# Hybrid decoder step: convolutions two tiles earlier, output-gate half tiles cut into pieces and the last tile moved beside the samples

## The chip, the cores and the metric

One Trainium2 chip (trn2), one core. The metric is the device time of one execution in microseconds; the runs of the kernel before are 3398.91, 3405.59 and 3402.51 us, median 3402.51.

## The reference

One inference step of two layers over 528 prompt tokens (16 learned and 512 given) and 8 samples of one token, 1024 channels. Each layer is an FFN, a mixer and a second FFN, each followed by a layer norm. The mixer projects x into the parts of two branches and of their gates. What this case touches is the first branch, an mLSTM with 4 heads of 128 channels:

```python
def prompt_mixer(parts, p, pos):
    cq, ckv, kr, qk, v, o, ig, fg, ga, gb = parts
    qk_c, conv_state = causal_conv(qk, ...)          # 4 taps
    q, k, vv, igh, lf = mlstm_inputs(qk_c, v, ig, fg)   # silu(qk_c), log_sigmoid(fg)
    carry, h_meta = mlstm_chunk(state0, ...)
    carry, h_rest = lax.scan(mlstm_chunk, carry, ...)
    y_a = mlstm_out(h, o, p)                         # head norm(h) * sigmoid(o), @ w_pa
```

`mlstm_chunk` computes, in a chunk of positions, decayed q·k scores times v plus the decayed state times q, divides by a stabilised denominator, and carries the state C, n, m on. The samples do the same for one token each, from their own states C (4 x 128 x 128 per sample). The output gate o is x @ w_in[:, o] + b, 512 channels.

## The kernel before

The layout is channels on partitions, 536 tokens along the free axis (528 of the prompt, 8 samples), in two halves of 268. Every wide matrix product is made of three fp32r products: weights and activations are split into an upper part (w_hi, x_hi) and the rest (w_lo, x_lo), and w_hi·x_hi, w_hi·x_lo and w_lo·x_hi are added in PSUM. A weight block is 128 x 1024 values in one of four slots. SyncE loads it (L382), ScalarE copies it to w_hi (`hi`, L1198), DVE takes the difference (`lo`, L1553), TensorE multiplies (`product`, L639) and frees the slot with `w_used`. Blocks are numbered in the order of use; `hi` and `lo` of block k + 4 stand beside the product of block k.

The order of work is written out by hand for each engine, with semaphores between them; nothing plans it. In the stage at hand, each layer, it is:

1. The line products. After the six tiles of the in-projection come 12 tiles `t_` (q and k: 0 to 7, v: 8 to 11). For each, ScalarE (L1275 ff.) makes `hi` of the block four on, waits for the product and copies it out of PSUM with the bias (L1282); from `t_ == 5` on it also applies the silu of the convolution of tile `t_ - 5` (`conv_out_silu`, L1255), and the eighth follows the loop. DVE (L1904 ff.) makes `lo`, at `t_ == 2` the gate scans (`gate_scans`), at 4 to 11 the convolution of tile `t_ - 4` (`conv`, L1669 and L1671), and at 11 that of the samples (L1678 to L1687). Then come the silu of the samples (L1287), a table load (L1191) and three exponentials of the gate rows (L1292 to L1294).
2. `mlstm` on TensorE (L723). It turns v for each of the six chunks of 88 positions and the samples (L729, seven banks), and the convolution state (L735); ScalarE copies these (L1301, L1304), and each copy counts `turned_read`. After the fourth copy TensorE computes half tile (0, 0) of the output gate, `gate_part(0, 0, 0, KT)`, 24 products of 268 columns (L747) into bank 3. After the last copy it does the inputs of chunk 0.
3. The chunks. `chunk_in(c)` gives the decay matrix with products of 4 contraction rows (L762, L764) and a mask (L765), the scores q·k (L768), k turned (L770) and the end-of-chunk weights spread over partitions (L779, again 4 rows). For each chunk c, TensorE spreads the second row of weights (L779), does `chunk_in(c + 1)`, 12 products of a half tile, waits for the chunk before (`ch_done`), does the denominator (L799), the state update (L801), the values (L803, L806) and again the denominator (L807), and then the other 12 products. ScalarE and DVE scale, invert and apply (L1331 to L1335, L1711 to L1721), and `gate_out` on ScalarE (L1310) copies the finished half tile out of bank 3. The next half tile may begin only after that copy: `gate_part` waits for `proj_read` when its `first` is 0. The eight half tiles are thus (0,0) before the chunks, (0,1) after the inputs of chunk 0, and one in each of the six chunks.
4. The samples. After a few small products (L813 to L820) TensorE loops over the eight samples: v spread over the partitions (L826, L827), `keep_warm(1, 12, 256)`, which is 12 bf16 products of 256 columns whose result nobody reads (L667), and the readout of the sample before (L832, eight products of one column). DVE updates the state (L1732, L1734, L1736) and makes `lo` of the four blocks of the next stage after samples 1, 3, 5 and 7; ScalarE makes their `hi`, then the sigmoids of the output gate (L1349) between two table loads.
5. The head norm (L841, L848) follows, and then the latent attention (L857 first).

Lines that say what a sentence can't:

```python
                pe.wait_ge(turned_read, l * 9 + 4)
                gate_part(0, 0, 0, KT)
...
                    if c + 1 < NCH:
                        chunk_in(c + 1)
                    gate_part(1 + c // 2, c % 2, 0, KT // 2)
...
                    gate_part(1 + c // 2, c % 2, KT // 2, KT)
```

Of the kernel before, what the change touches and what calls it, by code (L numbers as in the profile page):

```python
# [33 lines left out]
P = 128  # L34
# [13 lines left out]
KT = D_MODEL // P  # L48
# [12 lines left out]
PROJ = 6 + 3 * HA + 2 * HA  # L61
# [47 lines left out]
def hybrid_decoder_program(nc, A, O):  # L109
    ctx = ExitStack()  # L110
    with ctx:
# [511 lines left out]
        def _(pe):  # L623
# [99 lines left out]
            def mlstm(l):  # L723

                pe.wait_ge(proj_read, l * PROJ + 18 + 4)
# [12 lines left out]
                def gate_part(t_, half, first, last):  # L738

                    k = B_QK + 3 * HA + t_  # L740
                    if first == 0:
                        if half == 0:
                            ready(l, k)
                        pe.wait_ge(proj_read, l * PROJ + 18 + 2 * t_ + half + 4)
                    for kt in range(first, last):
                        for n, (w, part) in enumerate(THREE):
                            ins = mm(ps[:, 3, 0:HT], w[:, k % SLOTS, kt * P:(kt + 1) * P], XX[part][:, kt, half * HT:(half + 1) * HT],  # L747
                                     start=kt == 0 and n == 0, stop=kt == KT - 1 and n == 2)
                    if last == KT:
                        ins.then_inc(w_used if half else tile_made, 1)  # L750

                pe.wait_ge(turned_read, l * 9 + 4)
                gate_part(0, 0, 0, KT)
# [4 lines left out]
                def chunk_in(c):  # L758
# [6 lines left out]
                    mm(ps[0:CH, 0, 0:HA * CH], ident_b[:, :], mask_b[:, :].unsqueeze(1).to_broadcast([CH, HA, CH]), start=False, stop=True).then_inc(ch_in, 1)  # L765

# [20 lines left out]
                gate_part(0, 1, 0, KT)  # L787
                for c in range(NCH):
# [5 lines left out]
                    if c + 1 < NCH:  # L794
                        chunk_in(c + 1)
                    gate_part(1 + c // 2, c % 2, 0, KT // 2)
# [11 lines left out]
                    gate_part(1 + c // 2, c % 2, KT // 2, KT)  # L808
# [11 lines left out]
                turn(ps[0:DEC * HA, 3, 0:P], n_bh[:, :, :], ident[:, :]).then_inc(n_den, 1)  # L820
                for b in range(DEC + 1):
                    if b < DEC:
                        if b >= 2:
                            pe.wait_ge(c_new, l * DEC + b - 1)
                        row_b = ident_r[:, b:b + 1].to_broadcast([DEC, P])
                        mm(ps[:, 5 + b % 2, :], row_b, v_hi[:, :, :], start=True, stop=False)  # L826
                        mm(ps[:, 5 + b % 2, :], row_b, v_lo[:, :, :], start=False, stop=True).then_inc(c_vb, 1)  # L827
                        keep_warm(1, 12, 256)
# [354 lines left out]
        def _(act):  # L1183
# [73 lines left out]
            def in_projection(l):  # L1257
# [17 lines left out]
                for t_ in range(3 * HA):  # L1275
                    if t_ == 5:
                        tables(SILU)
# [5 lines left out]
                    if t_ >= 5:  # L1283
                        conv_out_silu(l, t_ - 5)
                conv_out_silu(l, 7)
# [4 lines left out]
            def mlstm(l):  # L1290
# [31 lines left out]

                gate_out(0, 0)
                chunk_act(0)
                gate_out(0, 1)
                for c in range(NCH):
# [9 lines left out]
                    gate_out(1 + c // 2, c % 2)  # L1336
# [7 lines left out]
                f(n_rows[:, :], ps[0:DEC * HA, 3, 0:P], ACT.Copy).then_inc(n_rows_made, 1)  # L1344
                for j in range(4):
                    hi(l, B_PAIR + j)
                tables(SIGMOID)
# [197 lines left out]
        def _(dve):  # L1545
# [143 lines left out]
            def mlstm(l):  # L1689
# [39 lines left out]
                for b in range(DEC):  # L1729
# [8 lines left out]
                    if b % 2:  # L1738
                        lo(l, B_PAIR + b // 2)
# [159 lines left out]
            with dve.Fori(0, DEPTH) as l:  # L1899
# [4 lines left out]
                for t_ in range(3 * HA):  # L1904
                    lo(l, B_QK + t_ + 4)
                    if t_ == 2:
                        gate_scans(l)
                        dve.wait_ge(pre_zeroed, l + 1)
                    if 4 <= t_ < 12:
                        conv(l, t_ - 4)  # L1910
                    if t_ == 11:
                        conv_samples(l)
# [78 lines left out]
```

## Time and profile before

| | us |
|---|---|
| median of 3 runs | 3402.51 (3398.91 to 3405.59) |
| profiled execution, its own time | 3390.82 |
| its span | 3389.2 |
| TensorE busy | 3202.9 |
| DVE busy | 1357.8 |
| ScalarE busy | 1071.0 |
| mean granted clock of TensorE | 0.967 |

The profile is of one execution. Engines are PE (TensorE products), PEld (its weight loads, beside PE), DVE (VectorE), ACT (ScalarE), POOL and SP (SyncE). The granted clock is the share of full speed that TensorE was given in a stretch: 1.00 is 2.4 GHz and 0.50 is 1.2 GHz. Times of rows are microseconds from the start of the span. The chain of waits is followed back from the last instruction: each piece is the work, or the wait, that the next one had to have. In the timelines the brackets give the idle time of the engine before the instruction and who ended it. An fp32 product appears as two instructions, an fp32r product as one. The stage above runs from 556.6 us to 711.7 us in layer 0 and from 2225.5 us to 2380.8 us in layer 1.

### The profile page before, as it was taken

To read this page: it belongs to the slowest core of one execution; us is meant where nothing else is said; L and a number is where in the kernel's file an instruction comes from. 1 tells how busy PE (TensorE), PEld (TensorE's weight loads), DVE (VectorE), ACT (ScalarE), POOL (GpSimd) and SP (SyncE) were. 2 spreads that over 40 slices of the span, in tenths; PEclk is the share of its full clock that TensorE was granted. 3 is DMA by queue.
4 is the path that set the end of the run, shared out by engine and by line. 5 is a ranking of instruction groups with operands and counts; after the bars stand their busy time and mean duration, and the time that the engine had idled before them with its cause. 6 is when DMAs were issued, how large, how long until landed. Compare 5 with 4: busy or idle time off the path is not lost.

```text
span 3389.2 us, 68441 instructions
## 1 busy us (share of the span) xinstructions
PE 3202.9 (95%) x27738; PEld 3007.9 (89%) x27738; DVE 1357.8 (40%) x1874; ACT 1071.0 (32%) x1585; POOL 133.6 (4%) x168
## 2 busy tenths in 40 slices
PE   8999999989998999999999999999899999999997
PEld 7999988867777989999999998988677789899996
DVE  3333345366333453333433334434653334533334
ACT  3222233244343323222232222332534433322223
POOL 0000000000330000000000000000013200000000
PEclk9999999799998999999999999988999989999999
DMA  5232221021552332222233222301035323223321
GB/s 134 87 90 83 82 73 49 7 59 55 204 221 56 87 93 69 87 86 85 60 101 92 86 82 61 95 23 47 23 116 221 147 75 100 62 87 88 88 86 55
DMA packets 443329, 296.56 MB, mean 88 GB/s; under 512 B 24327, under 2 KB 430571, under 8 KB 434985
## 3 DMA queue, kind: packets, MB, share of 16 engines
q1 hardware_dynamic: 430265, 217.05, 22.9%
q0 software_dynamic: 12928, 77.64, 6.1%
q8 instruction: 92, 1.51, 0.2%
q14 instruction: 44, 0.36, 0.0%
HBM read 286.44 MB, written 8.34 MB: 87 GB/s over the span
## 4 chain that ended last, share of the span: by engine, by line
PE 88%; DVE 5%; ACT 3%; issue 2%; DMA 0%; ACTq 0%; DVEq 0%; SPq 0%
PE ps L639 65%; PE ps L998 3%; PE ps L1013 2%; PE ps L747 2%; PE ps L1034 2%; PE ps L679 1%; PE ps L944 1%; DVE x_lo L1605 1%; PE ps L667 1%; PE ps L779 1%; PE ps L1016 1%; PE ps L935 1%; PE ps L922 1%; ACT prob L1418 1%; PE ps L1050 1%
## 5 line engine op out<-in xcount | busy, mean ns | idle before, releaser
L1553 DVE TENSOR_TENSOR w_lo<-w_raw,w_hi 128x1024 fp32r<-128x1024 f32 x436 | 533.5, 1225 | 1006.7 <-ACT w_hi L1198 1001.1
L639 PE MATMUL ps<-x_hi,w_hi 128*128 128x268 f32 x3904 | 814.1, 290 | 25.9 <-DVE x_lo L1605 17.6
L1198 ACT ACTIVATE w_hi<-w_raw 128x1024 fp32r<-128x1024 f32 x436 | 460.1, 1057 | 1170.6 <-PE ps L639 1158.7
L639 PE MATMUL ps<-x_lo,w_hi 128*128 128x268 f32 x3904 | 804.7, 288 | 0.0
L639 PE MATMUL ps<-x_hi,w_lo 128*128 128x268 f32 x3904 | 803.3, 287 | 0.0
L639 PEld LDWEIGHTS ps<-x_hi,w_hi 128*128 128x128 f32 x3904 | 612.9, 190 | 34.1 <-DVE x_lo L1605 24.5
L639 PEld LDWEIGHTS ps<-x_lo,w_hi 128*128 128x128 f32 x3904 | 615.4, 190 | 0.0
L639 PEld LDWEIGHTS ps<-x_hi,w_lo 128*128 128x128 f32 x3904 | 611.9, 189 | 0.0
L639 PE MATMUL ps<-h_hi,w_hi 128*128 128x268 f32 x1408 | 289.8, 288 | 5.0 <-issue 2.9
L639 PE MATMUL ps<-h_hi,w_lo 128*128 128x268 f32 x1408 | 290.9, 288 | 0.0
L639 PE MATMUL ps<-h_lo,w_hi 128*128 128x268 f32 x1408 | 289.4, 287 | 0.0
L639 PEld LDWEIGHTS ps<-h_hi,w_hi 128*128 128x128 f32 x1408 | 221.3, 189 | 5.7 <-issue 5.7
L639 PEld LDWEIGHTS ps<-h_hi,w_lo 128*128 128x128 f32 x1408 | 221.2, 190 | 0.0
L639 PEld LDWEIGHTS ps<-h_lo,w_hi 128*128 128x128 f32 x1408 | 220.7, 189 | 0.0
L1238 ACT ACTIVATE tmp<-ps 128x536 f32<-128x536 f32 x88 | 54.4, 618 | 376.6 <-PE ps L639 376.6
L1614 DVE TENSOR_TENSOR tmp<-tmp,ps 128x536 f32<-128x536 f32 x88 | 62.7, 713 | 256.2 <-PE ps L639 256.2
L1859 DVE COPY ckv_t<-ps 128x512 f32<-128x512 f32 x128 | 88.5, 691 | 176.6 <-PE ps L998 176.6
L1013 PE MATMUL ps<-ckv_t,q_cur 128*32 128x128 f32 x2048 | 82.5, 278 | 11.9 <-ACT ckv_t L1447 6.6
L1447 ACT ACTIVATE ckv_t<-ps 128x512 f32<-128x512 f32 x128 | 73.1, 599 | 58.3 <-PE ps L998 58.3
L1013 PEld LDWEIGHTS ps<-ckv_t,q_cur 128*32 128x32 f32 x2048 | 49.1, 109 | 37.8 <-issue 29.5
L1578 DVE SCALAR_TENSOR_TENSOR res<-ps,res 128x536 f32 x48 | 34.4, 717 | 110.2 <-PE ps L639 110.2
L667 PE MATMUL ps<-ones 128*128 128x256 bf16 x584 | 73.7, 279 | 0.0
(376 smaller groups left out, 3914.1 us busy)
## 6 DMA issues: line engine op xcount, KB each, us to landing
w_raw<-in_ffn_up SPq DMA_DIRECT2D x180, 512.0 KB, 3.8
w_raw<-in_w_in SPq DMA_DIRECT2D x72, 512.0 KB, 3.9
w_raw<-in_ffn_down SPq DMA_DIRECT2D x64, 512.0 KB, 3.8
w_raw<-in_ffn_down SPq DMA_DIRECT2D x32, 384.0 KB, 3.4
w_raw<-in_w_o SPq DMA_DIRECT2D x16, 512.0 KB, 3.8
c_smp<-in_state_C SPq DMA_DIRECT2D x16, 256.0 KB, 3.0
out_new_C_sample<-c_smp SPq DMA_DIRECT2D x16, 256.0 KB, 2.4
w_raw<-in_w_pa SPq DMA_DIRECT2D x16, 256.0 KB, 2.8
```

What stands on the lines that cost most here:

```text
L639: ins = mm(ps[0:m, 2 * p + half, 0:HT], w[:, s, off + t_ * m:off + t_ * m + m], x[part][:, k0 + t_, half * HT:(half + 1) * HT], start=firs ...
L667: mm(ps[:, bank, first:first + cols], warm[:, 0:P], warm[:, 0:cols], start=True, stop=True, skip_group_check=True)
L747: ins = mm(ps[:, 3, 0:HT], w[:, k % SLOTS, kt * P:(kt + 1) * P], XX[part][:, kt, half * HT:(half + 1) * HT], start=kt == 0 and n == 0, sto ...
L998: ins = turn(ps[:, 2 * (q % 2) + r, j * P:(j + 1) * P], page_buffer(b)[0][:, o:o + P], ident[:, :])
L1013: mm(ps[32 * j:32 * j + 32, 6, q * P:(q + 1) * P], q_cur[:, r, :], ckv_t[:, q % 2, r, j * P:(j + 1) * P], start=r == 0, stop=False, skip_g ...
L1034: ins = mm(ps[32 * j:32 * j + 32, 5, 0:KV_RANK], p_t[:, q, 32 * j:32 * j + 32], page_buffer(b)[0][:, o:o + KV_RANK], start=q == 0, stop=q ...
L1198: f(w_hi[:, s, :], w_raw[:, s, :], ACT.Copy).then_inc(hi_made, 1)
L1238: f(two(tmp[:, j, :]), pair(2 * j), ACT.Silu).then_inc(silu_done, 1)
L1447: f(ckv_t[:, q % 2, 0, :], ps[:, 2 * (q % 2), :], ACT.Copy).then_inc(pg_read_l, 1)
L1553: v.tensor_tensor(w_lo[:, s, :], w_raw[:, s, :], w_hi[:, s, :].bitcast(F32), ALU.subtract).then_inc(lo_made, 1)
L1614: v.tensor_tensor(two(tmp[:, j, :]), two(tmp[:, j, :]), pair(2 * j + 1), ALU.mult).then_inc(prod_done, 1)
L1859: v.tensor_copy(ckv_t[:, q % 2, 1, :], ps[:, 2 * (q % 2) + 1, :]).then_inc(pg_read_v, 1)
```

## The change

On ScalarE and DVE the convolutions, their silus and the gate scans move up: `conv` stands two tiles after its own tile, not four, and `conv_out_silu` three, not five; the scans go from tile 2 to tile 1, and the samples' convolution from tile 11 to tile 9. On TensorE the half tile ahead of the chunks goes; (0,0) stands after the inputs of chunk 0. Chunk c does the half tile `divmod(c + 1, 2)`, from (0,1) to (2,1), in four pieces of six products: after L779, inside `chunk_in` after L765, after `chunk_in`, and after L807. The last chunk has none. The two half tiles of gate tile 3 go to the samples, six products a sample, in the place of `keep_warm`. ScalarE copies them out before the sigmoids, and makes the last `hi` of the next stage's four after them; DVE makes the four `lo` after samples 2, 4, 6 and the last. One turn moves from bank 3 to a free part of bank 1.

```diff
@@ -58,7 +58,8 @@
...
 SLOTS, SLOT_COLS = 4, 1024
-PROJ = 6 + 3 * HA + 2 * HA
+LINE_TILES = 6 + 3 * HA
+PROJ = LINE_TILES + 2 * HA
 B_UP1, B_DN1, B_IN, B_QK, B_PAIR, B_MRG, B_WO, B_UP2, B_DN2, B_ALL = 0, 44, 68, 76, 92, 108, 140, 148, 192, 216
@@ -722,7 +723,7 @@
...
 
-                pe.wait_ge(proj_read, l * PROJ + 18 + 4)
+                pe.wait_ge(proj_read, l * PROJ + LINE_TILES + 4)
                 for c in range(NCH + 1):
@@ -741,7 +742,7 @@
...
                             ready(l, k)
-                        pe.wait_ge(proj_read, l * PROJ + 18 + 2 * t_ + half + 4)
+                        pe.wait_ge(proj_read, l * PROJ + LINE_TILES + 2 * t_ + half + 4)
                     for kt in range(first, last):
@@ -749,13 +750,11 @@
...
 
-                pe.wait_ge(turned_read, l * 9 + 4)
-                gate_part(0, 0, 0, KT)
                 pe.wait_ge(conv_silu, l * 9 + 9)
...
 
-                def chunk_in(c):
+                def chunk_in(c, gate=None):
 
@@ -763,6 +762,8 @@
...
                     mm(ps[0:CH, 0, 0:HA * CH], ident_b[:, :], mask_b[:, :].unsqueeze(1).to_broadcast([CH, HA, CH]), start=False, stop=True).then_inc(ch_in, 1)
+                    if gate is not None:
+                        gate_part(*gate, 2, 4)
 
@@ -784,7 +785,7 @@
...
                 chunk_in(0)
-                gate_part(0, 1, 0, KT)
+                gate_part(0, 0, 0, KT)
                 for c in range(NCH):
@@ -792,8 +793,10 @@
...
                     if c + 1 < NCH:
-                        chunk_in(c + 1)
-                    gate_part(1 + c // 2, c % 2, 0, KT // 2)
+                        gate = divmod(c + 1, 2)
+                        gate_part(*gate, 0, 2)
+                        chunk_in(c + 1, gate)
+                        gate_part(*gate, 4, 6)
                     if c:
@@ -805,7 +808,8 @@
...
                     mm(ps[:, 5, 0:HA * CH], ones[:, :], q_wn[:, :, :], start=False, stop=True, skip_group_check=True).then_inc(ch_out, 1)
-                    gate_part(1 + c // 2, c % 2, KT // 2, KT)
+                    if c + 1 < NCH:
+                        gate_part(*gate, 6, KT)
 
@@ -817,7 +821,7 @@
...
                 mm(ps[:, 2, 0:HA * DEC], ones[:, :], q_n[:, :, :], start=True, stop=True).then_inc(n_den, 1)
-                turn(ps[0:DEC * HA, 3, 0:P], n_bh[:, :, :], ident[:, :]).then_inc(n_den, 1)
+                turn(ps[0:DEC * HA, 1, P:2 * P], n_bh[:, :, :], ident[:, :]).then_inc(n_den, 1)
                 for b in range(DEC + 1):
@@ -825,7 +829,7 @@
...
                         mm(ps[:, 5 + b % 2, :], row_b, v_lo[:, :, :], start=False, stop=True).then_inc(c_vb, 1)
-                        keep_warm(1, 12, 256)
+                        gate_part(HA - 1, b // 4, 2 * (b % 4), 2 * (b % 4) + 2)
                     if b:
@@ -1273,16 +1277,15 @@
...
                 for t_ in range(3 * HA):
-                    if t_ == 5:
+                    if t_ == 3:
                         tables(SILU)
...
                     f(dst, pair((6 + t_) % 4), ACT.Identity, bias=bias).then_inc(proj_read, 1)
-                    if t_ >= 5:
-                        conv_out_silu(l, t_ - 5)
-                conv_out_silu(l, 7)
+                    if 3 <= t_ < 11:
+                        conv_out_silu(l, t_ - 3)
                 act.wait_ge(conv_done, l * 9 + 9)
@@ -1320,9 +1323,8 @@
...
 
+                chunk_act(0)
                 gate_out(0, 0)
-                chunk_act(0)
-                gate_out(0, 1)
                 for c in range(NCH):
@@ -1333,7 +1335,8 @@
...
                     f(r_den[:, :, :], r_den[:, :, :], ACT.Exp, scale=-1.0).then_inc(ch_rden, 1)
-                    gate_out(1 + c // 2, c % 2)
+                    if c + 1 < NCH:
+                        gate_out(*divmod(c + 1, 2))
                 act.wait_ge(smp_bc_made, l + 1)
@@ -1341,9 +1344,14 @@
...
                 act.wait_ge(n_den, l * 2 + 2)
-                f(n_rows[:, :], ps[0:DEC * HA, 3, 0:P], ACT.Copy).then_inc(n_rows_made, 1)
-                for j in range(4):
+                f(n_rows[:, :], ps[0:DEC * HA, 1, P:2 * P], ACT.Copy).then_inc(n_rows_made, 1)
+                for j in range(3):
                     hi(l, B_PAIR + j)
+                gate_out(HA - 1, 0)
+                gate_out(HA - 1, 1)
+                hi(l, B_PAIR + 3)
+                act.wait_ge(proj_read, (l + 1) * PROJ + 4)
+                act.sem_inc(waited, 1)
                 tables(SIGMOID)
@@ -1735,8 +1743,9 @@
...
                     dve.wait_ge(c_new, l * DEC + b + 1)
-                    if b % 2:
-                        lo(l, B_PAIR + b // 2)
+                    if b in (2, 4, 6):
+                        lo(l, B_PAIR + b // 2 - 1)
+                lo(l, B_PAIR + 3)
                 dve.wait_ge(n_abs, l + 1)
@@ -1903,12 +1912,12 @@
...
                     lo(l, B_QK + t_ + 4)
-                    if t_ == 2:
+                    if t_ == 1:
                         gate_scans(l)
                         dve.wait_ge(pre_zeroed, l + 1)
-                    if 4 <= t_ < 12:
-                        conv(l, t_ - 4)
-                    if t_ == 11:
+                    if 2 <= t_ < 10:
+                        conv(l, t_ - 2)
+                    if t_ == 9:
                         conv_samples(l)
```

## Rows read from the trace of the kernel before

**Rows 1.** The page, busy time of each engine: us (share of span) and instructions.

```profile
PE 3202.9 (95%) x27738; PEld 3007.9 (89%) x27738; DVE 1357.8 (40%) x1874; ACT 1071.0 (32%) x1585; POOL 133.6 (4%) x168
```

**Rows 2.** Windows: length; busy of PE, PEld, DVE, ACT, POOL; granted clock; DMA; GB/s.

```profile
573.99:666.44 92.45, 90.89 (x572) 81.17 (x571) 26.55 (x54) 20.78 (x44) 0.00 (x0) 0.80 0.00 1
...
2225.53:2380.76 155.23, 136.78 (x860) 117.45 (x860) 67.09 (x121) 52.96 (x98) 0.00 (x0) 0.83 0.14 35
```

**Rows 3.** Chain of waits, layer 0, head: start us, us, engine, written tile, line, count.

```profile
556.62 1.07 ACT w_hi L1198
...
569.25 4.81 PE ps L747 x24
574.06 0.75 PE ps L762 x2
...
577.83 3.15 PE ps L747 x24
```

**Rows 4.** Timeline of ScalarE, head: start, us, line, operation; in brackets idle and releaser.

```profile
558.17 0.72 ACT L1255 ACTIVATE qk<-conv_acc,prm 128x528 f32<-128x528 f32 x1
...
564.16 0.26 ACT L1287 ACTIVATE qk<-conv_s 128x64 f32<-128x64 f32 x1 [1.64 <-DVE conv_s L1687]
...
570.83 1.05 ACT L1304 ACTIVATE conv_out<-ps 11x512 f32<-11x512 f32 x2
```

**Rows 5.** Windows of layer 0, cut where the granted clock changes; columns as in Rows 2.

```profile
566.10:572.80 6.70, 4.58 (x20) 3.98 (x21) 0.83 (x2) 5.77 (x13) 0.00 (x0) 0.50 0.37 107
...
583.10:600.10 17.00, 17.00 (x73) 15.32 (x72) 2.93 (x6) 2.17 (x5) 0.00 (x0) 0.50 0.00 0
...
610.50:630.80 20.30, 20.30 (x162) 18.15 (x161) 7.75 (x17) 6.09 (x13) 0.00 (x0) 1.00 0.00 1
...
675.30:696.40 21.10, 20.61 (x162) 17.10 (x160) 18.84 (x27) 4.57 (x6) 0.00 (x0) 1.00 0.55 154
```

**Rows 6.** Chain of waits, layer 0, the chunks.

```profile
596.92 1.24 PE ps L807 x2
...
606.62 2.98 PE ps L747 x12
...
613.30 0.63 PE ps L807 x2
...
615.40 1.05 PE ps L779 x8
...
624.97 0.63 PE ps L807 x2
...
646.39 1.94 PE ps L779 x8
...
654.63 0.64 PE ps L807 x2
...
657.40 0.48 ACT og L1310
...
662.90 0.64 PE ps L807 x2
```

**Rows 7.** Chain of waits, layer 0, the samples.

```profile
670.92 0.72 PE ps L826
...
672.07 2.67 PE ps L667 x12
...
677.07 0.79 PE ps L832 x8
...
696.46 4.06 PE ps L841 x16
```

**Rows 8.** Timeline of DVE beside one line tile.

```profile
551.78 1.23 DVE L1553 TENSOR_TENSOR w_lo<-w_raw,w_hi 128x1024 fp32r<-128x1024 f32 x1 [1.90 <-ACT w_hi L1198]
```

**Rows 9.** Timeline of ScalarE, the two table loads around the sigmoids.

```profile
675.03 1.28 ACT L1191 ACT_TABLE_LOAD   x1
...
678.60 1.28 ACT L1191 ACT_TABLE_LOAD   x1
```

## The prediction

> **What bounds the kernel now.** I read the page first: TensorE is busy for 95% of the span [rows 1], so the time is TensorE's work, its clock, and the few places where it waits. The change touches one stage of each of the two layers, so I asked for its windows next. From the end of the last line product to the first product of the latent attention the stage takes 155.23 us in layer 1, at a mean granted clock of 0.83 [rows 2]. Layer 0 has the same stage 1669 us sooner; what follows is worked there and taken twice.
>
> The chain of waits shows three parts.
>
> (a) The head. The last line product ends at 556.62. TensorE turns v, then waits while the chain runs through DVE's last convolution, the samples' silu, a table load and the copies of v; it then does half tile (0,0) in 4.81 us and begins the chunks at about 574 [rows 3]. ScalarE's timeline shows why: the samples' silu starts at 564.16, and the last of the copies that TensorE needs ends 7.72 us later, at 571.88 [rows 4].
>
> (b) The six chunks, 573.99 to 666.44, 92.45 us at a mean clock of 0.80 [rows 2]: 40% of it, some 37 us, at the lower of the two levels (1.2 against 2.4 GHz). TensorE does not idle there: in 583.1 to 600.1 it is busy for 17.00 of 17.00 us at 0.50 [rows 5]. The ends of L807 (the last narrow product of a chunk) give the cycles: 598.16, 613.93, 625.60, 655.27 (two cycles), 663.54 [rows 6], so 15.77, 11.67, twice 14.8, and 8.27 for the last. The 11.67 lies wholly at the upper level [rows 5]; the other three full ones pay 4.1 + 6.3 = 10.4 us for some 22.5 us at the lower level, 0.46 us for each. For 37.5 us that is 17.3 us, and the stage at the upper level throughout would take 75.1.
>
> (c) The samples: L826 starts at 670.92, the mean products of the head norm (L841) at 696.46, 25.5 us [rows 7]. The first 12 warming products run at the lower level (2.67 us); by the second iteration the clock is up and stays (1.00 from 675.3 to 696.4). There DVE is busy for 18.84 of 21.10 us: it sets this loop, TensorE only follows [rows 5, 7].
>
> **The change part by part, for one layer.**
>
> 1. Convolutions two tiles sooner. DVE's last convolution and the samples' (some 5 us on the chain now) go beside the last line products, where DVE has room: it idles 1.90 us ahead of each tile's weight difference [rows 8]. The samples' convolution makes one difference late by 0.5 us, the gate scans, moved one tile up, make another late by their length; each is due three products later, and ScalarE's silu table comes two tiles sooner, so this costs nothing. The cover for both is the line products themselves: without it the whole chain of [rows 3] would be back. The samples' silu can then start where ScalarE starts the silu of channel 6 now, 558.17 instead of 564.16: 6.0 us. Everything behind it on ScalarE moves with it, so the copies end at 565.9, and the chunks no longer wait for half tile (0,0) but start there: 573.99 − 566.0 = **−8.0 us**. Ends: −6.0 if a copy of v waits for its turns, −8.0. The half tile itself is not saved: it goes where (0,1) stood.
>
> 2. Half tiles in the chunks. Product counts stay (24 for a half tile). The last chunk loses its half tile and the wait ahead of it: it waited for ScalarE's copy of the half tile before (0.48 from 657.40), then did 12 products (1.6 us), so the last cycle goes from 8.27 to about 6.8: **−1.5**. But that wait moves: each half tile now starts right after L779, not behind the chunk's input products, and its bank is free only when ScalarE has done L1331, L1334, L1335 and L1310, 657.88 − 655.27 = 2.6 us after L807's end at 655.27 [rows 6]. TensorE has 0.75 (six products, a quarter of 3.15) and 1.05 (L779) to do meanwhile, so it waits 0.8 us in four chunks at the upper level (behind it stand the next chunk's inputs, and behind these ScalarE's dec_m and DVE's s_m): **+3.3**. At the lower level, where the same two take 1.5 and 1.94, it is hidden: ends 0 and 3.3.
>
> 3. The clock in the chunks. It fell each time after the run of L779, L762 and L764 (4 of 128 rows in use) and came back after 12 wide products followed by the value products (2.98 us at the lower level [rows 6]). The change shortens the narrow runs and dissolves the runs of 12 into sixes: it helps against falls and hinders returns. No row shows such a mixture. Ends: no lower level at all (0 us), and every chunk wholly at the lower level (a cycle of about 21 us, +9 on each). Between ends this far apart I stay with the nearest row, the present stage: a chunk's mixture of products is the same, so the same 17.3 us. The head adds to it: TensorE still idles for about 4 us ahead of the chunks, after which the clock fell before too (0.50 from 566.1 [rows 5]). Then it was a half tile that ran at that level; now it is chunk 0's input products, 3.8 us at the upper level (574.06 to 577.83) and some 6.8 at the lower, 1.8 to 1.9 times that by L779's 1.05 and 1.94 [rows 6], and the half tile behind them takes 4.81 instead of 3.15 [rows 3]: +4.7. Stage (b) is 75.1 − 1.5 + 3.3 + 17.3 + 4.7 = 98.9 against 92.45: **+6.5**.
>
> 4. Samples. 12 warming products of 256 columns go, 6 useful ones of 268 come. At the upper level that saves 0.7 us an iteration, but DVE sets the pace there, so it gains little. At the lower level an iteration costs TensorE 1.15 (L826, L827: 672.07 − 670.92) + 1.49 (half of 2.98) + L832's eight, 0.79 at the upper level and 1.9 times that by L779's pair, 1.5: 4.15 us [rows 6, 7], against the 2.8 that DVE takes. TensorE then sets the loop: 8 × 4.15 = 33.2 against 25.5, +7.7. Which level? Ahead of the loop TensorE has nearly nothing for 7 us (663.54 to 670.92), so it enters at the lower level as before; what raised the clock was a run of 12 products in one stretch, and the loop's wide products are now half as many and scattered. I take the lower level: **+7.7**; ends −3.5 (DVE's pace from the first iteration) and +9.
>
> 5. Behind the samples. At the lower level the first two of L841's four heads take 1.9 times 1.01 us each, a quarter of 4.06 [rows 7]: **+1.8**; ends 0 and 3.6, all four. The sigmoids and their two table loads were hidden in the samples [rows 9]; now they follow the last half tile: its copy 0.48, one w_hi 1.07 [rows 3], and 4.85 for the tables and sigmoids, some 6.4 us. Their cover, L832 twice, DVE's last update and weight difference, L841's first head and its centring, is about as long: I take 0 (up to +1.5; all 6.4 without it). The n row's turn only changes its bank. The added wait on ScalarE is for its own copies: nothing. The pair's loads on SP leave 1 to 8 us later and have 25 us in hand; POOL and its queue are not passed.
>
> Sum: −8.0 + 6.5 + 7.7 + 1.8 = +8.0 a layer, **+16.0 us**. The profiled execution, 3390.82 us (3389.2 of it span, 1.6 around it), becomes 3407. The median of the runs stands 11.7 us above it, at 3402.5, so I predict **3419 us**. A measurement of this kernel tells about 0.2% (6.8 us) from no change.
>
> **A rule that speaks the other way.** In the rows the clock is at 0.50 while TensorE is busy without a gap [rows 5], so gaps alone do not explain it. The Trainium skill, page "TensorE: Matmul & The Clock Gate", section "Why this matters for your kernels", says to avoid long TensorE idle gaps between bursts, and promises the upper level otherwise. By that rule chunks and samples would both stay up (rival B); the trace disagrees for the chunks.
>
> **The rivals.**
> - A, the clock holds in the chunks and falls in the samples: scattered half tiles keep the narrow runs short enough. −8.0, chunks 75.1 + 1.8 + 4.7 − 92.45 = −10.9, then +9.5: −9.4 a layer, 3384 us. For it: narrow runs of 3 us become runs of 1 to 2. Against it: 5 to 6 above. It decides if at most one chunk in six shows 0.50. Chance 0.10.
> - B, it holds in the samples too: −8.0 − 15.6 − 3.5 = −27 a layer, 3348 us. This is what TensorE without long gaps would get, if gaps alone moved the clock. Against it: [rows 5]. The rule of the Trainium skill's page "TensorE: Matmul & The Clock Gate" gives this case. Chance 0.04.
> - C, samples hold, chunks as forecast: −8.0 + 6.5 − 3.5 = −5.0 a layer, 3392 us. Against it: the seven empty microseconds before. Chance 0.04.
> - D, no difference: the chunks come out 8 us a layer better than forecast and pay for the samples. 3403 us. Chance 0.11.
> - E, worse: one more cycle a layer wholly at the lower level, +6: 3431 us; two, 3443. Chance 0.13, the second 0.04 of it. Against it: the present dips last 6.7 us, one of them 17, not a whole cycle of 21.
> - The forecast, 0.58.
>
> **Numbers.** Faster is A, B, C: 0.18. Same is D: 0.11. Slower is the rest: 0.71. The range leaves out A and B (0.14) and the top of E (0.04): 3390 to 3440. It takes in C, D and the bounds of parts 1, 2 and 5 together (−2 to +4 a layer).
>
> **What the profile would show.** Right: L762 of chunk 0 starts some 9.5 us after the last line product (17.4 now); ScalarE's L1310 releases TensorE in up to four chunks; granted clock 0.50 between the first L826 and L841, iterations of 4.1 us, and L832 at twice its 0.1 us. Wrong: a clock of 1.00 in the samples (part 4 falls, and with it the sign), or a chunk stage under 85 us (part 3). If the conv gain is under 6 us, part 1 is wrong.

## The result, and the profile after

The changed kernel takes 3434.89 us (median of four runs, 3429.75 to 3440.60). The kernel before, run beside it, takes 3400.71 us (3397.84 to 3405.59). The ratio is 1.0101, with a 95% interval of 1.0083 to 1.0120: slower by 34 us. The forecast was 3419 us in 3390 to 3440. Sign and range hold; the loss is about twice the forecast 16 us.

The page, busy time of each engine, against [rows 1]:

```profile
PE 3245.6 (94%) x27546; PEld 3040.7 (88%) x27546; DVE 1358.3 (39%) x1874; ACT 1069.8 (31%) x1585; POOL 133.6 (4%) x168
```

TensorE issues 192 matrix products less (the 2 × 96 warming products that went) and is busy for 42.7 us more. The profiled execution took 3440.6 us, with a span of 3439.0, and is the longest of its four; that of before, 3390.82, is below all four of the runs beside it. So the two profiled executions stand 49.8 us apart and the medians 34.2. The mean granted clock says the same of the other runs: 0.948 to 0.951 in the four of the changed kernel, 0.962 to 0.967 in the 25 of the kernel before that ran beside e1 to e4.

Windows of the changed kernel. The columns are those of [rows 2]: length; busy time of PE, PEld, DVE, ACT and POOL; granted clock; DMA share; GB/s. The rows are layer 0's chunk stage, a stretch inside it and one that begins at its end, both at 0.50, a stretch behind the samples, the samples themselves, and the whole stage of layer 1 from its first chunk product on.

```profile
565.22:678.94 113.72, 106.54 (x546) 92.29 (x547) 27.60 (x56) 19.41 (x42) 0.00 (x0) 0.67 0.00 1
594.90:611.80 16.90, 16.90 (x73) 14.89 (x72) 1.42 (x3) 1.32 (x3) 0.00 (x0) 0.50 0.00 1
670.00:724.40 54.40, 49.76 (x184) 41.52 (x184) 26.00 (x42) 12.63 (x21) 0.00 (x0) 0.50 0.29 73
724.60:734.70 10.10, 5.61 (x23) 3.83 (x21) 7.24 (x12) 8.66 (x14) 0.00 (x0) 1.00 0.17 45
685.04:719.99 34.95, 34.54 (x129) 28.91 (x128) 21.20 (x30) 7.24 (x11) 0.00 (x0) 0.50 0.36 102
...
2258.61:2430.91 172.30, 156.05 (x727) 132.46 (x727) 61.25 (x107) 41.84 (x79) 0.00 (x0) 0.64 0.10 26
```

The chunk stage takes 113.72 us at a mean clock of 0.67, where before it took 92.45 at 0.80 [rows 2]. A mean clock of 0.67 means that some 75 us of it ran at the lower level; summed from the places where the granted clock changes, it is 76.2 us, against 37.5 before. One stretch of 54.4 us lies wholly at 0.50. It holds the last chunk's end, the whole sample loop and the first mean products. With the clock at 0.50, TensorE is busy for 16.90 of 16.90 us; with the clock at 1.00, in 724.6 to 734.7, it is busy for 5.61 of 10.10. So the share of busy time doesn't tell the level.

The chain of waits, layer 0: start us, us, engine, written tile, line, count.

```profile
549.97 5.83 PE ps L640 x47
...
565.22 1.44 PE ps L761 x2
...
572.25 5.66 PE ps L748 x24
...
592.90 0.48 ACT og L1313
593.42 1.00 PE ps L748 x6
...
597.03 1.34 PE ps L748 x6
...
602.33 1.64 PE ps L748 x6
...
685.13 0.72 PE ps L830
685.85 0.43 PE ps L831
686.27 1.64 PE ps L748 x6
...
690.70 1.50 PE ps L836 x8
...
720.01 6.11 PE ps L845 x16
```

(L748, L761, L780, L830, L836, L845 and L1313 are the L747, L762, L779, L826, L832, L841 and L1310 of before.) The line products end at 555.80 and the first chunk product starts at 565.22, 9.4 us later, where 17.4 us lay between them before [rows 3]. ScalarE's copy of the half tile before releases TensorE ahead of the pieces of six. An iteration of the samples is 0.72 + 0.43 + 1.64 + 1.50 = 4.29 us.

What TensorE waited for from its first chunk product to the samples of layer 0: total us, times, the longest. The changed kernel (the 3.6 us are those ahead of the first product), then the kernel before:

```profile
PE ps L761 <- ACT conv_out L1307: 3.6, 1, 3.6
PE ps L748 <- ACT og L1313: 3.1, 4, 0.9
PE ps L817 <- DVE qk L1729: 2.9, 1, 2.9
PE ps L823 <- DVE q_n L1736: 1.3, 1, 1.3
PE ps L802 <- DVE qk L1729: 1.1, 1, 1.1
```

```profile
PE ps L813 <- DVE qk L1721: 1.4, 1, 1.4
PE ps L819 <- DVE q_n L1728: 1.3, 1, 1.3
```

The wait for DVE at the end of the chunks (L817, the L813 of before) grows from 1.4 to 2.9 us, because the 12 products that filled it are gone. In layer 1 the four waits for ScalarE's copy add up to 3.4 us.

By stage, from the starts of the same products in both traces (the head from the start of the last line product, 0.3 us before it ends), for layer 0; layer 1 agrees within 0.4 us in each:

| stretch | before | after | difference |
|---|---|---|---|
| last line product to first chunk product | 17.7 | 9.7 | −8.0 |
| chunks | 92.4 | 113.7 | +21.3 |
| chunks to samples | 4.4 | 6.1 | +1.7 |
| samples | 25.6 | 35.0 | +9.4 |
| head norm to latent attention | 15.3 | 17.3 | +2.0 |
| sum | 155.4 | 181.8 | +26.4 |

### The profile page after: what moved, and what is told of

Same layout as the page of the kernel before. It is cut to its first block, busy times and chain, and to the rows that moved or that the text cites. A ratio compares the mean times of both kernels' runs of the same rounds, so it can differ in the third digit from the quotient of the medians.

```text
span 3439.0 us, 68057 instructions
## 1 busy us (share of the span) xinstructions
PE 3245.6 (94%) x27546; PEld 3040.7 (88%) x27546; DVE 1358.3 (39%) x1874; ACT 1069.8 (31%) x1585; POOL 133.6 (4%) x168
## 4 chain that ended last, share of the span: by engine, by line
PE 88%; DVE 5%; ACT 4%; issue 2%; DMA 0%; ACTq 0%; DVEq 0%; SPq 0%
PE ps L640 64%; PE ps L1002 3%; PE ps L1017 2%; PE ps L748 2%; PE ps L1038 2%; PE ps L680 1%; PE ps L948 1%; DVE x_lo L1613 1%; PE ps L1020 1%; PE ps L939 1%; PE ps L836 1%; PE ps L780 1%; PE ps L926 1%; ACT prob L1426 1%; DVE att_nm L1816 1%
## 5 line engine op out<-in xcount | busy, mean ns | idle before, releaser
L1242 ACT ACTIVATE tmp<-ps 128x536 f32<-128x536 f32 x88 | 54.4, 618 | 377.2 <-PE ps L640 377.2
L948 PE MATMUL ps<-v_c,prob_t 88*88 88x66 f32 x672 | 69.6, 244 | 0.3
```

What stands on the lines that cost most here:

```text
L948: ins = mm(ps[0:CH, 6 + hh, q * (DV + 2):(q + 1) * (DV + 2)], prob_t[:, n % 2, kt, :], v_c[:, kt, hh, :], start=kt == 0, stop=kt == q)
L1242: f(two(tmp[:, j, :]), pair(2 * j), ACT.Silu).then_inc(silu_done, 1)
```

## The experiments

The first theory, T1, is that the change loses its time to TensorE's clock: its order of narrow and wide products leaves the engine at the lower level longer, in the chunks and in the samples. T2 is in each run the best rival, and each expectation names it. Wide products are those of 128 rows and 160 to 268 columns (the half tiles, the warming products); most of the others have 4 or 88 rows, or 88 columns, and are called narrow. Times are medians, ratios are to the kernel before, run beside each on the same chip; windows and stage lengths are of the one profiled execution of each.

**e1: the convolutions alone** (kernel before, with this part of the change)

```
-                    if t_ >= 5:
-                        conv_out_silu(l, t_ - 5)
-                conv_out_silu(l, 7)
+                    if 3 <= t_ < 11:
+                        conv_out_silu(l, t_ - 3)
...
-                    if 4 <= t_ < 12:
-                        conv(l, t_ - 4)
-                    if t_ == 11:
+                    if 2 <= t_ < 10:
+                        conv(l, t_ - 2)
+                    if t_ == 9:
```

> Part 1 alone, on the kernel before: convolutions, silus, gate scans and the samples' convolution two tiles sooner; half tile (0,0) stays ahead of the chunks and all half tiles and the warming products stay where they were. Theory T1 (the loss of the whole change is the clock's, in the chunks and in the samples): part 1 is a gain by itself, 6 to 8 us a layer, and since half tile (0,0) fills the gap behind the turned v the clock need not fall before the chunks; 3380 to 3390 us, chunk 0's first product some 10 us after the last line product. Rival T2 (the sooner chunks only start at the lower level and give the gain back): 3400 us.

Measured: 3384.33 us, ratio 0.9964 [0.9946, 0.9981]. The head falls from 17.7 to 10.1 us: 6.0 from ScalarE, and 1.6 because half tile (0,0), which stays ahead of the chunks here, runs at the upper level and takes 3.22 us instead of 4.81 [rows 3]. The chunks take 92.49 us in layer 0, exactly as before, and 84.50 in layer 1. The samples take 32.28 and 27.35 instead of 25.6: they were entered at another moment and ran at the lower level for part of the way (mean clocks 0.71 and 0.85), with nothing changed in them.

**e2: the changed kernel with each half tile in two runs of twelve**, as before the change

```
-                        gate_part(*gate, 0, 2)
-                        chunk_in(c + 1, gate)
-                        gate_part(*gate, 4, 6)
+                        chunk_in(c + 1)
+                        gate_part(*gate, 0, 4)
...
-                        gate_part(*gate, 6, KT)
+                        gate_part(*gate, 4, KT)
```

> The changed kernel with the pieces put together again: 12 products behind the chunk's input products and 12 behind L807's place, as before the change; convolutions, the idle last chunk and the last tile beside the samples stay. T1: the split is the larger half of the loss; the chunk stage goes from 114 us to some 95, the samples stay at the lower level (35 us); 3400 to 3412 us. T2 (the loss is in the samples, the chunks are slow because they start cold): chunk stage stays above 108 us, over 3425 us.

Measured: 3399.94 us, ratio 1.0012 [0.9994, 1.0030]: no difference from before, 35 us under the changed kernel. The chunks take 97.0 and 90.6 us instead of 113.7 and 114.1. T2 (over 3425 us) falls. So the four pieces in the chunks cost what the whole change lost; the samples (35.0 us, wholly at 0.50) and the head are those of the changed kernel.

**e3: the kernel before with half the warming products**

```
-                        keep_warm(1, 12, 256)
+                        keep_warm(1, 6, 256)
```

> The kernel before with 6 warming products a sample in place of 12, nothing else. It takes work away. T1: the samples' loop falls to the lower level, L832's eight take 1.5 us in place of 0.8, the loop goes from 25.5 us to 26 to 30 and the head norm behind it grows by 2; 3403 to 3416 us. T2 (warming products are ballast beside DVE's work): 3398 to 3401 us and granted clock 1.00 in the loop.

Measured: 3411.20 us, ratio 1.0035 [1.0016, 1.0054]. In the profiled execution (3415.94 us) the samples take 33.0 us at 0.50 throughout, in both layers, instead of 25.6. Not every execution was so: the ten runs go from 3393.12 us at a mean clock of 0.961 to 3425.57 at 0.952. In the median, taking work away made the kernel 11 us slower, which a theory of ballast can't give.

**e4: the changed kernel with warm samples**

```
+                keep_warm(6, 24)
                 pe.wait_ge(n_made, l + 1)
...
                         gate_part(HA - 1, b // 4, 2 * (b % 4), 2 * (b % 4) + 2)
+                        keep_warm(0, 6)
```

> The changed kernel with the clock held up in the samples by more work: 24 warming products ahead of the samples' first products and 6 more a sample beside the six useful ones. T1: the loop comes back to the upper level, from 35 us to some 26, less 2.5 us for the ahead ones; chunks as in the changed kernel (114); 3415 to 3428 us, faster than the changed kernel although TensorE does more. T2 (TensorE is the bound by its count of products): slower than the changed kernel, over 3440 us.

Measured: 3418.05 us, ratio 1.0069 [1.0049, 1.0089]: some 17 us under the changed kernel with 144 products more, so T2 (over 3440 us) falls. The samples take 25.8 us at 1.00, 9.2 less than in the changed kernel, and the stretch ahead of them 2.8 and 2.4 more. But the chunks, where nothing was edited, take 113.6 us in layer 0 and only 102.1 in layer 1, where the changed kernel has 114.1: 12 of the 25 us between the two profiled executions come from there. So e4 shows what the level is worth in the samples, not how the whole loss divides; the table of stages does that.

**e5 and e6: a version that beats both.** e6 is e1 with

```
+                keep_warm(6, 20)
                 pe.wait_ge(n_made, l + 1)
```

and e5 is e6 with, behind the mask product of each chunk's inputs,

```
+                    keep_warm(1, 4, 352, 160)
```

> The kernel before with the convolutions two tiles sooner, six warming products of 120 columns ahead of the samples' n product, and one wide product of 160 columns in each chunk's inputs behind the mask product; no half tile is moved. T1 (the clock is what the change lost): the chunk stage spends less than 25 us of each layer at the lower level (37.5 before), the samples none or nearly none (4.4 before), so about 3371 us, 29 below the kernel before. T2 (the added products are ballast, and only the head's gain counts): six such products and six more in the chunks cost 1 to 3 us a layer, so 3386 to 3390 us, worse than the convolutions alone (3384).

> As the run before it, without the wide product in the chunks' inputs. T1: the samples enter at the upper level and take about 26 us (32.3 and 27.4 with the convolutions alone), the chunks stay near the 84 to 93 us of the convolutions alone: about 3379 us. T2: the six warming products only lengthen the stretch ahead of the samples by 0.5 to 1 us a layer: 3385 to 3387 us.

Measured: e5 3370.59 us, ratio 0.9924 [0.9901, 0.9947]; e6 3365.19 us, ratio 0.9916 [0.9889, 0.9943]. Windows of e6: chunks and samples of layer 0, then of layer 1.

```profile
567.18:653.23 86.05, 84.63 (x572) 75.59 (x570) 27.29 (x56) 20.64 (x44) 0.00 (x0) 0.86 0.00 1
659.50:683.06 23.56, 23.14 (x178) 18.77 (x176) 20.84 (x30) 9.00 (x12) 0.00 (x0) 1.00 0.53 147
2220.72:2305.21 84.49, 83.07 (x572) 74.26 (x570) 27.29 (x56) 20.64 (x44) 0.00 (x0) 0.88 0.00 1
2311.48:2335.09 23.61, 23.19 (x178) 18.78 (x176) 20.84 (x30) 9.00 (x12) 0.00 (x0) 1.00 0.53 147
```

and the chain of waits of e6, one iteration of its sample loop:

```profile
663.84 0.79 PE ps L833 x8
664.62 0.42 PE ps L827
665.04 0.23 PE ps L828
665.28 1.42 PE ps L667 x12
```

The expectations describe the edits with wrong counts: the entry is warmed with twenty products of 256 columns, not six of 120, and e5 adds four products of 160 columns a chunk, not one. The stretch ahead of the samples grows from 4.3 us in e1 to 6.3, and the loop is then entered at the upper level and takes 23.6 us, 9 and 4 less than in e1. So 2 us spent bring back more than their price, as T1 has it; T2's 3385 to 3387 us are 20 too high, T1's 3379 still 14. e5 came out at T1's time but not for T1's reason: its chunks should have spent less than 25 us at the lower level, and it was 30.7 in both layers. Its 48 products in the chunks bought nothing there, against 23.9 and 20.5 us in e6. The two are not told apart by their runs: the intervals overlap, and e6's six runs go from 3359.87 to 3385.96 us. In the median e6 is the fastest version here, 34 us under the kernel before and 70 under the changed one.

**e7: the changed kernel with the pieces off the wait.** None behind the value products, six in the inputs, twelve behind the inputs, six behind the last narrow product.

```
-                        gate_part(*gate, 2, 4)
+                        gate_part(*gate, 0, 2)
...
-                        gate_part(*gate, 0, 2)
                         chunk_in(c + 1, gate)
-                        gate_part(*gate, 4, 6)
+                        gate_part(*gate, 2, 6)
```

> The changed kernel with the same 24 products in the same chunks, dealt out differently: none behind the value products, six in the inputs, twelve in one run behind the inputs, six behind the last narrow product. The bank is long free at each of these places. T1: what the change lost in the chunks is the clock, and twelve in one run give it back: the chunk stage 95 to 98 us (113.9 in the changed kernel), its time at the lower level 40 to 55 us (76), the samples as in the changed kernel at the lower level: about 3404 us. T2 (the loss is the wait for the copy of the half tile before and the start of each piece): only 0.5 us in four chunks and one start of 0.3 us in five go, the stage takes 110 us, its time at the lower level stays near 76: about 3427 us.

Measured: 3415.19 us, ratio 1.0055 [1.0039, 1.0072], between the two. The windows show why neither expectation was met: the chunk stages of layer 0 and of layer 1, in one execution, the one faster than T1 had it, the other near T2.

```profile
565.95:655.10 89.15, 85.10 (x546) 75.08 (x546) 27.65 (x56) 19.41 (x42) 0.00 (x0) 0.81 0.00 1
2236.41:2343.55 107.14, 103.11 (x546) 90.72 (x546) 27.63 (x56) 19.61 (x42) 0.00 (x0) 0.66 0.00 1
```

The same 546 products, in the same order, with the same work on DVE and ScalarE, take 89.15 us at a mean clock of 0.81 and 107.14 at 0.66. The time at the lower level is 34.5 and 73.0 us. Its difference, 38.5 us, costs 18.0: 0.47 us for each us, the rate that the prediction read as 0.46 from [rows 6]. This pair alone shows what the clock costs with everything else held still. It shows two things more. In e7 TensorE waits for no copy of a half tile, in neither layer, and layer 1 spends 73.0 us at the lower level all the same: the waits of the changed kernel are not needed for that. And a run of twelve in each chunk did not keep the clock up there.

**e8: the kernel before with the split alone**

```
+                    gate = (1 + c // 2, c % 2)
+                    gate_part(*gate, 0, 2)
                     if c + 1 < NCH:
-                        chunk_in(c + 1)
-                    gate_part(1 + c // 2, c % 2, 0, KT // 2)
+                        chunk_in(c + 1, gate)
+                    else:
+                        gate_part(*gate, 2, 4)
+                    gate_part(*gate, 4, 6)
...
-                    gate_part(1 + c // 2, c % 2, KT // 2, KT)
+                    gate_part(*gate, 6, KT)
```

> The kernel before with one thing changed: the half tile of a chunk is done in four pieces of six products, at the places of the changed kernel, not in two of twelve. Convolutions, head, last chunk's half tile and warming products stay as they were. T1: the split alone costs the clock, the chunk stage goes from 92.4 to 108 to 113 us with 65 to 80 us at the lower level (37.5): 3425 to 3435 us. T2 (waits and starts): two more starts of 0.3 us in six chunks and the wait of 0.8 us in five, some 6 to 8 us a layer at the most with an unchanged clock, stage 98 to 100 us: 3412 to 3416 us.

Measured: 3443.60 us, ratio 1.0141 [1.0125, 1.0158], the slowest of all. Windows: chunks and samples of layer 0, then of layer 1.

```profile
574.22:675.87 101.65, 96.04 (x571) 84.19 (x570) 26.53 (x54) 20.37 (x44) 0.00 (x0) 0.78 0.00 1
680.18:717.35 37.17, 36.65 (x177) 27.09 (x176) 21.19 (x30) 9.02 (x12) 0.00 (x0) 0.60 0.33 93
2263.67:2367.80 104.13, 97.77 (x571) 85.27 (x570) 26.55 (x54) 20.26 (x44) 0.00 (x0) 0.77 0.00 1
2373.35:2405.72 32.37, 31.86 (x177) 24.00 (x176) 21.09 (x30) 9.01 (x12) 0.00 (x0) 0.71 0.38 107
```

T1 had the chunks at 108 to 113 us with 65 to 80 at the lower level, T2 at 98 to 100 with the clock unchanged; they take 101.7 and 104.1, with 44.4 and 47.8 at the lower level (37.5 before). At 0.46 us for each, the clock is 3 to 5 of the 9 to 12 us that the stage grew; the other 6 to 7 are waits and starts, as T2 had them. The other half of the loss is where no edit was made: the samples take 37.2 and 32.4 us instead of 25.6, with the twelve warming products of before still there. So the time is past T1's, and T2's 3412 to 3416 fall, but not for T1's reason: in the chunks T2 was the nearer one, and most of what the clock cost, it cost in the samples. Twelve warming products a sample alone do not hold the upper level in this loop; it also hangs on the state in which the loop is entered, as e1 had shown too.

**e9: e4 with work added in the chunks.** At two places of each chunk's inputs:

```
+                    keep_warm(1, 6, 352, 160)
```

> The changed kernel with the samples kept warm, as in e4, and now twelve wide products of 160 columns more in each chunk's inputs (six behind the mask product, six behind the products of q and k), whose results nothing reads: 72 products a layer, 72 times some 0.08 us is 5.5 us of TensorE's time at the upper level and twice that at the lower. T1 (the chunks lose their time to the clock, and wide products give it back): time at the lower level in the chunk stage falls from 76.0 and 50.7 us in e4 to 20 to 35, the stage itself from 113.6 and 102.1 to 93 to 102 us although work is added, about 3395 us. T2 (the chunks lose their time to waits and starts at the pieces, the clock only follows): the added work adds to TensorE, the stage gets 5 to 10 us longer than in e4, 3429 to 3438 us.

Measured: 3409.76 us, ratio 1.0020 [1.0005, 1.0035], against 1.0069 [1.0049, 1.0089] for e4. Chunk stages of e9, layers 0 and 1:

```profile
564.82:668.48 103.66, 96.15 (x618) 83.72 (x618) 27.62 (x56) 19.41 (x42) 0.00 (x0) 0.80 0.00 1
2241.63:2348.22 106.59, 99.08 (x618) 86.19 (x618) 27.64 (x56) 19.41 (x42) 0.00 (x0) 0.77 0.00 1
```

and of e4:

```profile
565.02:678.61 113.59, 106.46 (x546) 92.36 (x546) 27.66 (x56) 19.41 (x42) 0.00 (x0) 0.67 0.00 1
2253.29:2355.40 102.11, 94.68 (x546) 82.25 (x546) 27.66 (x56) 19.41 (x42) 0.00 (x0) 0.75 0.00 1
```

T2 falls by the runs: with 144 products more than e4, all ten (3406 to 3412 us) are below e4's four (3416 to 3424). T1's size is missed, 3395 forecast: the time at the lower level went from 76.0 and 50.7 us to 42.2 and 48.6, not to 20 to 35. The gain is all in layer 0; in layer 1, where e4 was at the lower level for only 50.7 us, the added products bought 2 us of the upper level and the stage got 4.5 us longer.

## Why the prediction was right, and where it was off

The runs give one way to separate the clock from everything else. Take 0.46 us off each stage for each us that it spent at the lower level; the rest is what the stage would take at the upper level throughout, in us:

| kernel | chunk stage, layers 0 / 1 | at the lower level | rest |
|---|---|---|---|
| before | 92.4 / 92.5 | 37.5 / 37.5 | 75.2 / 75.2 |
| e1 (convolutions) | 92.5 / 84.5 | 37.5 / 20.5 | 75.2 / 75.1 |
| e6 (entry warmed) | 86.0 / 84.5 | 23.9 / 20.5 | 75.1 / 75.1 |
| e5 (e6, work added) | 91.1 / 91.0 | 30.7 / 30.7 | 77.0 / 76.9 |
| e2 (runs of twelve) | 97.0 / 90.6 | 52.6 / 39.4 | 72.8 / 72.5 |
| e7 (off the wait) | 89.1 / 107.1 | 34.5 / 73.0 | 73.3 / 73.6 |
| after | 113.7 / 114.1 | 76.2 / 76.6 | 78.6 / 78.9 |
| e4 (warm samples) | 113.6 / 102.1 | 76.0 / 50.7 | 78.6 / 78.8 |
| e8 (split alone) | 101.7 / 104.1 | 44.4 / 47.8 | 81.2 / 82.1 |
| e9 (work added) | 103.7 / 106.6 | 42.2 / 48.6 | 84.2 / 84.2 |

Kernels with the same chunk code agree within 0.4 us however far their clocks lie apart (e8's two layers within 0.9). e9 stands 5.5 us over e4, which is its 72 added products a layer at the upper level, and e5 1.8 over e6 with 24. The split of the loss can be read from this table, per layer:

- **Part 1, the head: right.** Forecast −8.0, measured 17.7 to 9.7, −8.0. e1 alone gains 7.6 there, and its median is 15.5 us under that of before.
- **Part 2, the last chunk and the wait: mechanism right, one term short.** The wait for the copy of the half tile was forecast at 0.8 us in four chunks, 3.3; the trace has 3.1 and 3.4 in four, at most 0.9 each. The last chunk's gain was −1.5 forecast; e2 against before gives 72.7 − 75.2 = −2.5. The prediction read a wait for ScalarE's copy into the last chunk of [rows 6]; it is at most 0.2 us (the products of L779 end at 657.78, L747 starts at 657.92). Where the gain beyond −1.5 comes from is not shown. From e2 to after the rest grows by 6.1, so some 3.0 beside the wait. Of these, 1.1 is a new wait that the prediction didn't have: without its half tile, the last chunk's L802 waits for DVE's L1729 (e2, whose second run of twelve covers it, doesn't). The other 1.9 are the places where a wide run begins, ten more in a layer: behind L780 a run of six takes 1.64 us, inside the inputs 1.34, at the same clock. That a run has a price to begin was nowhere in the sum: it took six as half of twelve, 1.49 for 2.98. How the 3.0 divide is not exact: e7 has the new wait of 1.1 and five more beginnings than e2, and its rest is only 0.7 above.
- **Part 3, the clock in the chunks: the step that failed.** The prediction wrote "Between ends this far apart I stay with the nearest row, the present stage: a chunk's mixture of products is the same, so the same 17.3 us", and added 4.7 for the head. That is 22.0 us for the clock; measured, over both layers, is 0.46 × 76.4 = 35.1, against 17.3 before. The term is +17.8 rather than +4.7. The mixture was the same, but the order and the entry were not. In [rows 6] the clock came back behind a run of twelve wide products and value products together. The changed kernel has no run of twelve behind chunk 0, and once down it stayed down for 17.1 us at a time, twice in each layer (once in each before). e2, which has the twelve back, has 52.6 and 39.4 us at the lower level. But the order alone does not decide: e8, which has the sixes behind the old head, has only 44.4 and 47.8; e4, with the chunks of the changed kernel, has 50.7 in one layer; e7, with a run of twelve, 73.0 in one. The prediction had said that the change "hinders returns" and then priced this at nothing.
- **Ahead of the samples: not priced.** L817 and what follows runs at the lower level now, 6.1 us instead of 4.4: +1.7.
- **Part 4, the samples: right in mechanism.** Forecast: the lower level throughout, iterations of 4.15 us, +7.7. Measured: 0.50 throughout, 4.29, +9.4; the iteration was 0.14 short, again because six products behind narrow ones take 1.64 us and not 1.49. e4 (25.8 us at 1.00) and e3 (33.0 at 0.50 with half the warming) show that it is the clock. One reading was wrong: DVE does not set this loop at the upper level. In e6 TensorE is busy for 23.14 of 23.56 us there, DVE for 20.84, and the chain of waits of an iteration, 0.79 + 0.42 + 0.23 + 1.42 = 2.9 us, holds TensorE alone. The forecast doesn't rest on this reading, but its bound of −3.5, by which rivals B and C price the samples, does.
- **Part 5, head norm: right.** L845 takes 6.11 us against 4.06 [rows 7], the stage +2.0 against +1.8 forecast. The sigmoids cost nothing more.

Together: forecast +8.0 a layer, measured +26.4. The chunks are 14.8 of the missing 18.4 (13.1 the clock, 2.8 wait and starts, −1.0 the last chunk, rounded), the rest the samples and the stretch ahead of them, 1.7 each. Twice 26.4 is 52.8, against the 49.8 between the two profiled executions. Between the medians it is 34: the executions of one kernel differ, and the slower ones have the lower mean clock. e6 shows how much that is: its six runs go from 3359.87 us at a mean clock of 0.975 to 3385.96 at 0.966.

That the measured 3434.89 lies inside 3390 to 3440 is in part luck. For the profiled execution the prediction had 3407 us, and it took 3440.6, 34 more. The prediction then added 11.7 us, by which the median of before stood above its profiled execution; in the changed kernel the median stands 5.7 below. These 17 us took half of the error back.

So the case that came true is rival E, "one more cycle a layer wholly at the lower level", in its second form, two cycles: +12 a layer over the forecast, for which the clock term gives +13.1. It had 0.13, 0.04 of it in that form. Against it the prediction held that "the present dips last 6.7 us, one of them 17": a statement on the kernel before. Rivals A, B and C needed the upper level in the chunks or in the samples, and both were lost. The prediction's rule for itself (a first chunk product 9.5 us after the last line product, measured 9.4, ScalarE's copy releasing TensorE in four chunks, 0.50 between the first v spread and the head norm) came out in all its points, with iterations of 4.29 us for 4.1; "L832 at twice its 0.1 us" too, 1.50 for eight.

On the Trainium skill's rule (page "TensorE: Matmul & The Clock Gate", section "Why this matters for your kernels"), which promised the upper level to a TensorE without long gaps: the trace disagrees once more, in 594.9 to 611.8, where the engine is busy for 16.90 of 16.90 us at 0.50.

**What stays open.** That the loss is mostly time at the lower level is shown; why the clock goes down or stays down in a given chunk is not. The split behind the old head (e8) has 44.4 and 47.8 us at the lower level, the new head without the split (e2) 52.6 and 39.4 and both together 76.2 and 76.6; what adds these 30 us when the two meet is not known. e1, e4, e7 and e8 show that a stage's level also hangs on how it is entered, and T1's forecasts for the lower level's time in e5, e7, e8 and e9 missed by 5 to 21 us. A version with the shorter rest of e2 and e7 (73 us, against 75 before) and e6's clock was not tried.

## What to carry to other kernels

Where TensorE is the bound and a stage mixes narrow with wide products, read the granted clock before and after an edit, not only waits and counts: spreading one wide run thin over the narrow ones, or taking warming products away, can cost more than every wait that it closes. Keep wide products together (35 us here, e2 against the changed kernel), put one such run ahead of a loop that starts behind a pause (e6), and judge such an edit by its upper-level length and its time at the lower level separately, over several runs: one trace can show a stage at either level, as e7's two layers do. When a nearest row stands in for an order that no row shows, price the far end too: here it was two more cycles, and it was what happened.

## What the runs showed of the hardware that was not expected

- One piece of code has two speeds in one execution: e7's chunk stage takes 89.15 us in layer 0 and 107.14 in layer 1, at mean clocks of 0.81 and 0.66.
- Removing work can slow a kernel, and adding it can speed it up: six warming products an iteration less cost 11 us in the median (e3); 144 wide products more brought the ratio from 1.0069 to 1.0020 (e9 against e4); 40 of 256 columns took e1's 0.9964 to 0.9916 (e6).
- The clock can stay at 0.50 for 54.4 us with TensorE busy for 49.76 of them, and stand at 1.00 while it is busy for 5.61 of 10.10.
- An edit in one stage shows in the next, untouched one: e8's samples took 37.2 and 32.4 us instead of 25.6.
- At the lower level products of one column are slower too, L836's eight 1.50 us against 0.79 [rows 7]; of the pair that spreads v, L830 takes 0.72 us where e6's L827 takes 0.42.
